# Norm sums of five stages: seven squared tiles added on GpSimd, two ones-products instead of eight

## The edit

GpSimd now adds up the squares of tiles 0 to 6 in a buffer `sq_sum` (row 1 of `val`, which is free there): one addition of tiles 0 and 1, then five more, six in each stage. `summed_units` places them between the `lo` of the stage, each behind the `lo` of a unit that is one or two ahead. Counting up `sq_used` is now GpSimd's work for these tiles. TensorE makes one product with ones for the sum, after the stage's last tile, and one for the eighth tile, where it stood before. The GpSimd loops of these five stages are written out.

```diff
+        SQ0 = {"wout": 20, "down_b": 36, "glu": 52, "dn0": 60, "wo": 73}
+        SUM_AFTER = {"wout": V0["merge"] + 8, "down_b": V0["up_b"] + 16, "glu": V0["up_b"] + 16,
+                     "dn0": V0["gu0"] + 22, "wo": V0["gu0"] + 22}
+        sq_sum = val[:, 1, :]
...
-                def add_squares(g, j):
-                    pe.wait_ge(sq_full, j * 2 + (sq0[0] + g + 1))
-                    pe.matmul(ps[:, 7, :], ones[:, :], sq[:, (sq0[0] + g) % 2, :], start=at_start[0], stop=False,
-                              skip_group_check=True).then_inc(sq_used, 1)
-                    at_start[0] = False
+                def add_squares():
+                    last = n // sums - 1
+                    assert sq0[0] == SQ0[phase]
+                    pe.wait_ge(sq_used, sq0[0] + last + CREDIT)
+                    pe.matmul(ps[:, 7, :], ones[:, :], sq_sum, start=True, stop=False, skip_group_check=True)
+                    if not hold:
+                        pe.wait_ge(sq_full, sq0[0] + last + 1)
+                        pe.matmul(ps[:, 7, :], ones[:, :], sq[:, (sq0[0] + last) % 2, :], start=False, stop=False,
+                                  skip_group_check=True).then_inc(sq_used, 1)
...
-                    if sums and s % deep == deep - 1 and s >= deep:
-                        add_squares(s // deep - 1, j)
...
-                if sums and not hold:
-                    add_squares(n // sums - 1, 0)
                 if sums:
+                    add_squares()
                     stat[0] += n // sums - hold
...
+            def add_square(phase, i):
+                q0 = SQ0[phase]
+                pool.wait_ge(sq_full, q0 + i + 1)
+                if i == 1:
+                    pool.wait_ge(val_lo, SUM_AFTER[phase] + CREDIT)
+                    pool.tensor_tensor(sq_sum, sq[:, q0 % 2, :], sq[:, (q0 + 1) % 2, :], ALU.add).then_inc(sq_used, 2)
+                else:
+                    pool.wait_ge(sq_used, q0 + i + CREDIT)
+                    pool.tensor_tensor(sq_sum, sq_sum, sq[:, (q0 + i) % 2, :], ALU.add).then_inc(sq_used, 1)
+
+            def summed_units(phase, n, every, ahead):
+                for s in range(n - ahead):
+                    lo(U0[phase] + s + 1 + ahead, U0[phase] + s + 1 + ahead)
+                    i, rest = divmod(s + ahead, every)
+                    if rest == 0 and 1 < i <= KD - 1:
+                        add_square(phase, i - 1)
...
-                units("wout", KD)
+                summed_units("wout", KD, 1, 0)
...
-                units("down_b", 16, per=4)
+                summed_units("down_b", 16, 2, 0)
...
-                units(phase, 16, per=4)
+                summed_units(phase, 16, 2, 0)
...
-                units_behind("glu", 16, per=4)
+                summed_units("glu", 16, 2, 1)
...
-                units_behind("wo", KD)
+                summed_units("wo", KD, 1, 1)
```

More of the change, by code:

```diff
@@ L687, in body @@
                     mm.then_inc(w_used, 1)
-                    if sums and s % deep == deep - 1 and s >= deep:
-                        add_squares(s // deep - 1, j)
                     if behind:
                         behind(s)
-                first_tile, at_start = [v is not None], [True]
+                first_tile = [v is not None]
                 skip = 0
@@ L1482, in work @@
                         square_of(src, s // every, i, ready(i), gain)
+                assert squared[0] == SQ0[phase]
                 if behind:
```

## The program it belongs to

```python
def rms_norm(x, w):
    x32 = x.astype(jnp.float32)
    y = x32 * lax.rsqrt(jnp.mean(x32 * x32, axis=-1, keepdims=True) + EPS)
    return (y * w.astype(jnp.float32)).astype(x.dtype)
...
        x = x + rms_norm(merged @ w_out[l], norm_mix_post[l])
        h = rms_norm(x, norm_ffn_pre[l])
        f = jnp.square(jax.nn.relu(h @ w_ff1[l])) @ w_ff2[l]
        x = x + rms_norm(f, norm_ffn_post[l])
...
    val, gate = jnp.split(z @ w_glu, 2, axis=-1)
    return val * jax.nn.sigmoid(gate)
...
            x = x + o @ mla_w_o[j]
        x = x + swiglu_ffn(rms_norm_2(x, ffn_norm[layer]), ffn_w_gate_up[layer], ffn_w_down[layer])
```

## The kernel as it stood

| | |
|---|---|
| median of 3 runs | 2362.03 us (2359.61 to 2363.41) |
| the profiled execution: its own time | 2361.22 us |
| its span, first to last instruction | 2359.4 us |
| TensorE matmul busy | 2255.2 us, 96% of the span |
| TensorE weight loads busy | 1737.5 us, 74% |
| GpSimd busy | 974.4 us, 41% |
| VectorE busy | 942.2 us, 40% |
| ScalarE busy | 784.8 us, 33% |
| mean granted TensorE clock | 0.98 of full speed |

### Its profile

One profiled execution on the slowest core, in us unless ns is written; L12 is line 12 of the kernel. 1 busy time (PEld: TensorE's weight loads), 2 busy tenths in 40 slices (PEclk: granted clock), 3 DMA queues, 4 the chain that ended last, 5 costly groups with the idle time before them and its releaser, 6 DMA issues. The chain is left out here.

```text
span 2359.4 us, 31619 instructions
## 1 busy us (share of the span) xinstructions
PE 2255.2 (96%) x11865; PEld 1737.5 (74%) x11865; DVE 942.2 (40%) x1346; ACT 784.8 (33%) x1213; POOL 974.4 (41%) x505
## 2 busy tenths in 40 slices
PE   6999889999989999998989999999999999999999
PEld 3688668788757788776767788887766457888887
DVE  3475343222237636962453233332245443333300
ACT  4341462222233222222143322222365453222211
POOL 3321454545426534643214455553343003555543
PEclk9999999999999999999999999999998899999999
DMA  3220212333213333533742323332221002332322
GB/s 113 74 83 15 63 37 76 93 98 95 84 61 104 102 113 115 154 114 134 219 148 89 90 95 97 98 99 96 72 90 54 1 1 80 98 98 93 108 95 88
DMA packets 69560, 214.60 MB, mean 91 GB/s; under 512 B 15560, under 2 KB 22600, under 8 KB 67424
## 3 DMA queue, kind: packets, MB, share of 16 engines
q1 hardware_dynamic: 60816, 197.40, 26.4%
q10 hardware_dynamic: 8656, 15.98, 1.9%
HBM read 196.31 MB, written 18.87 MB: 91 GB/s over the span
## 5 line engine op out<-in xcount | busy, mean ns | idle before, releaser
L1257 POOL TENSOR_TENSOR w_lo<-w_raw,w_hi 128x1024 fp32r<-128x1024 f32 (+2 forms) x299 | 763.5, 2554 | 1110.8 <-ACT w_hi L1420 1110.7
L625 PE MATMUL ps<-h_hi,w_hi 128*128 128x512 f32 x1536 | 614.3, 400 | 46.5 <-DVE h_lo L2005 16.5
L1420 ACT ACTIVATE w_hi<-w_raw 128x1024 fp32r<-128x1024 f32 (+2 forms) x299 | 329.8, 1104 | 918.5 <-PE ps L625 880.8
L625 PE MATMUL ps<-h_hi,w_lo 128*128 128x512 f32 x1536 | 601.6, 392 | 0.0
L625 PE MATMUL ps<-h_lo,w_hi 128*128 128x512 f32 x1536 | 601.4, 392 | 0.0
L625 PEld LDWEIGHTS ps<-h_hi,w_hi 128*128 128x128 f32 x1536 | 290.3, 189 | 140.3 <-issue 46.5
L625 PEld LDWEIGHTS ps<-h_hi,w_lo 128*128 128x128 f32 x1536 | 290.3, 189 | 61.7
L625 PEld LDWEIGHTS ps<-h_lo,w_hi 128*128 128x128 f32 x1536 | 290.7, 189 | 60.9 <-issue 3.1
L625 PE MATMUL ps<-e_hi,w_hi 128*128 128x512 f32 x352 | 140.6, 399 | 1.6 <-POOL w_lo L1257 1.6
L625 PE MATMUL ps<-e_hi,w_lo 128*128 128x512 f32 x352 | 140.4, 399 | 0.0
L625 PE MATMUL ps<-e_lo,w_hi 128*128 128x512 f32 x352 | 138.8, 394 | 0.0
(11 more groups left out here) (429 smaller groups left out, 3186.1 us busy)
## 6 DMA issues: line engine op xcount, KB each, us to landing
w_raw<-in_w SPq DMA_DIRECT2D x267, 512.0 KB, 3.6
w_raw<-in_w SPq DMA_DIRECT2D x32, 704.0 KB, 4.2
w_raw<-in_w SPq DMA_DIRECT2D x12, 768.0 KB, 4.4
scratch_l<-stage ACTq DMA_DIRECT2D x16, 256.0 KB, 2.3
scratch_c<-p_buf ACTq DMA_DIRECT2D x8, 512.0 KB, 3.1
l_all<-scratch_l SPq DMA_DIRECT2D x4, 1024.0 KB, 6.2
c_pow<-scratch_c SPq DMA_DIRECT2D x4, 1024.0 KB, 7.3
toep<-scratch_t SPq DMA_DIRECT2D x4, 1024.0 KB, 8.1
```

The costliest lines, as they stand in the source:

```text
L625: mm = pe.matmul(out, w[:, slot, w0 + k, 0:m], o[:, k0 + k, :], start=first and k == 0 and n == 0, stop=last and k == k_n - 1 and n == 2)
L1257: pool.tensor_tensor(w_lo[:, slot, 0:k_n, :], w_raw[:, slot, 0:k_n, :], w_hi[:, slot, 0:k_n, :], ALU.subtract).then_inc(lo_done, 1)
L1420: act.activation(w_hi[:, slot, 0:k_n, :], w_raw[:, slot, 0:k_n, :], ACT.Copy).then_inc(hi_done, 1)
```

## On the chip

Change in run time: -0.95%.

The changed kernel takes 2339.64 us (median of 4 runs, 2337.89 to 2341.96), the kernel before beside it 2361.99 (4 runs). The ratio is 0.9905, with a 95% interval of 0.9890 to 0.9919: 22.35 us less, where 23.5 were forecast; the forecast time was 2338.5. The profiled execution took 2337.89 us.

What follows compares the result with a forecast made beforehand. TensorE's matmul chain, with ones-products in it, was taken to bound the kernel. 24.4 us for 28 products, less 0.2 in `down_b` and 0.7 for clock, made 23.5: 2338.5 us, range 2333.5 to 2346.

Steps and rivals of the forecast that it cites:

- Price of a product, 0.87 us: In the five stages with a sum, each ones-product costs TensorE 0.87 us: 16.27 us a tile in `dn0`, 15.40 in `dn1`.
- 28 of 30 on the path: Of 30 removed products, the first in `down_b` and in `dn0` gain nothing, ahead of waits; 28 gain 24.4 us.
- Additions of 1.29 us, hidden: Thirty GpSimd additions, 1.29 us each like the subtractions of that size, fit its idle time and cost nothing in `wout`, `wo`.
- the 0.5 us that I had left: At the end of `wo`, the last addition ends at 1985.99, the matmuls at 1986.50: hidden with 0.5 us left.
- The road of a late addition: An addition could delay the next `lo` queued behind it on GpSimd, for which TensorE would wait; in `wout` cost none.
- 0.2 us in `down_b`: In `down_b`, a `lo` slowed next to VectorE's backlog costs some 0.1 us each for two tiles.
- Clock behind the longer wait, 0.7 us: The `dn0` wait, grown to 2.49 us, sometimes lowers TensorE's clock, costing 1.4 us; half of that is counted.
- The 2.49 us in `dn0` come into that reach: The grown `dn0` wait counts among waits of about 2.12 us, as at `gu0`, that sometimes cost 1.4 us of clock.
- The sum: Whole kernel: 24.4 - 0.2 - 0.7 = 23.5 us gained, giving 2338.5 us.
- GpSimd as the bound: Rival, chance 0.03: in `wout` and `wo`, additions over 3.2 us hold TensorE up; at 6 us each, 2372.

## Review

### Why the prediction was right, and where a step was not

- **Price of a product, 0.87 us.** Confirmed: 0.87 to 0.88 in each of the stages, and 0.87 put back in `dn1`.
- **28 of 30 on the path.** Confirmed by two products put back for nothing, and by the first product of `dn0`, worth 0.85 once its wait was gone. The wait in `down_b` was never taken away. The waits came out at 1.38 and 2.47 us, forecast 1.42 and 2.49.
- **Additions of 1.29 us, hidden.** Hidden, yes; the size was off. Fifteen of the thirty took 1.73 to 2.28 us beside a VectorE operation (the last section), all of them in `down_b` (three), `glu` and `wo` (six each), 46.6 us in all instead of 38.7. In `wo` the 0.5 us that I had left was thereby used up: the last addition ends at 1963.57, and the sum product starts at 1963.66. Left out, they changed no stage.
- **The road of a late addition.** I followed only GpSimd's own queue. The doubled additions showed another, through `sq` to ScalarE and its `w_hi`; with single ones it costs nothing.
- **0.2 us in `down_b`.** Measured 0.29, and it stays without the additions: the slow `lo` is VectorE's backlog.
- **Clock behind the longer wait, 0.7 us.** The step "The 2.49 us in `dn0` come into that reach" failed. The granted clock of the four us behind that wait and behind those at `gu0` and `gu1`, in the changed kernel:

```profile
1594.20:1598.20 4.00, 3.98 (x17) 3.25 (x18) 0.00 (x0) 0.00 (x0) 4.00 (x2) 1.00 0.54 180
1322.90:1326.90 4.00, 4.00 (x11) 3.14 (x12) 1.08 (x2) 0.63 (x1) 3.87 (x2) 0.57 0.58 146
1978.70:1982.70 4.00, 4.00 (x18) 3.31 (x19) 1.09 (x2) 0.63 (x1) 3.92 (x2) 1.00 0.52 141
```

  It was 1.00 behind the longer wait, here and in the six other profiles that have it, so this term was nothing. Of the waits of 2.12 us, two in each of twelve profiles, the clock fell behind ten, at either place, at both or at neither; a fall costs 1.6 us, forecast 1.4. The step had taken the length of the wait for what decides. Why the longer wait is spared stays open.
- **The sum.** The five stages gave 24.09 us, forecast 24.2 ahead of the clock term. The two profiled spans differ by 23.6 and the medians by 22.35. In the profiles the rest lies in stages that the change doesn't touch: 2.1 us less ahead of `wout`, 1.3 more between `down_b` and `glu` and again between `dn0` and `wo`, steps that other runs of the same kernel take or not. The 1.1 us between forecast and median is of the size of one such step. That it isn't more owes something to luck: without the clock term, which didn't come, the forecast would have been 2337.8, 1.8 under the median.
- **GpSimd as the bound.** The pace past the threshold was right (7.66 a unit with four additions, some 5.3 us), the price too low: the two-unit stages and the ends of `wout` and `wo` pay as well, which the rival's sum left out.

### What to carry to other kernels

An operation taken off the busiest engine pays only if no wait stands behind it on that engine whose end is set elsewhere; look for the next wait, and count what lies ahead of it as nothing until the wait itself goes. The engine that takes the work over needs room between two of its own jobs, not a low share of busy time, and the buffers that the moved work holds longer are a second road for the delay. Where single stages repeat to hundredths of a microsecond and the whole doesn't, compare stages.

### What the runs showed of the hardware

**GpSimd's additions stretch beside VectorE.** GpSimd and then VectorE in `down_b` of the changed kernel:

```profile
1025.28 2.59 POOL L1263 TENSOR_TENSOR w_lo<-w_raw,w_hi 128x1024 fp32r<-128x1024 f32 x1 [6.29 <-ACT w_hi L1443]
1027.83 1.73 POOL L1316 TENSOR_TENSOR val<-sq 128x512 f32<-128x512 f32 x1
1029.53 2.85 POOL L1263 TENSOR_TENSOR w_lo<-w_raw,w_hi 128x1024 fp32r<-128x1024 f32 x1
```

```profile
1025.68 2.74 DVE L2554 TENSOR_TENSOR turn_tmp<-turn_h,base 128x512 f32<-128x512 f32 x1
1028.45 1.67 DVE L2555 TENSOR_TENSOR turn_tmp<-turn_h,base 128x512 f32<-128x512 f32 x1
1030.15 2.78 DVE L2556 TENSOR_TENSOR turn_h<-turn_tmp,turn_tmp 128x512 f32<-128x512 f32 x1
```

Each of these VectorE operations takes 0.69 us when undisturbed. The first ends 0.55 us behind the `lo`, at 1028.42, and the addition's 1.73 are its usual 1.29 and 0.44 more; the second ends 0.56 behind the addition. I read this as the two engines taking turns: VectorE's operation that was held up goes ahead of GpSimd's next one. The Trainium skill (SBUF — State Buffer, "SBUF: two separate sides") tells of a lock for the whole instruction; these rows agree with it, and they give the price for GpSimd, 0.44 us an addition here and 0.98 beside an operation of 128x1024. In `glu` and `wo` the operation beside each addition is VectorE's `h_lo` (L2029), held up by the `lo` ahead of it: 1.59 to 2.26 us, and 0.75 at each stage's last tile.

**The clock in the attention stage.** Behind the same wait of 2.22 or 2.23 us, the next 40 us were granted 0.57 in eleven profiles, 0.62 in one and 1.00 in one, the kernel with additions four times; there the stretch from `dn0` to `wo` took 228.98 us, elsewhere 242.5 to 245.6. So the lower clock costs some 15 us of this stage, and the same wait stood ahead of it in all thirteen. Eight of the 29 executions of the kernel before that stood beside the written-out loops took 2349 to 2352 us at a mean granted clock of 0.982 to 0.986, the other 21 took 2358 to 2368 at 0.976 to 0.980; that this stage is where they differ is not shown. What tips the clock is open.
